# A transformer block and a mixed second block on one core: the order of small TensorE jobs between the weight projections

**Profile.** How to read it: one execution, slowest core, us unless ns; L and a number is a source line. 1 busy time by engine, 2 the same in 40 slices (tenths; PEclk the granted TensorE clock), 3 DMA queues, 4 the chain that set the end, 5 groups by cost and what they waited for, 6 DMA issues and landing times.

```text
span 1835.7 us, 26806 instructions
## 1 busy us (share of the span) xinstructions
PE 1782.7 (97%) x10594; PEld 1596.0 (87%) x10594; DVE 1186.0 (65%) x1551; ACT 1019.7 (56%) x1391; POOL 127.5 (7%) x212
## 2 busy tenths in 40 slices
PE   7999999999999999999999999999999869989998
PEld 7988888888989888888899888999999758889997
DVE  5856676667657566665777765766657856466654
ACT  6854556454677555744565855654456135554544
POOL 5000000000000000000000001300016700000000
PEclk9999999999999999999999999999999989989999
DMA  9546555566665555556566553666665115346663
GB/s 289 165 145 175 164 166 155 174 193 196 196 183 150 161 162 166 160 172 188 181 213 177 167 184 115 175 186 187 187 186 175 54 46 159 116 140 185 188 188 115
DMA packets 161948, 306.76 MB, mean 167 GB/s; under 512 B 12346, under 2 KB 16356, under 8 KB 161696
## 3 DMA queue, kind: packets, MB, share of 16 engines
q1 hardware_dynamic: 158928, 298.91, 54.2%
q0 software_dynamic: 2896, 6.15, 1.0%
HBM read 303.97 MB, written 1.05 MB: 166 GB/s over the span
## 4 chain that ended last, share of the span: by engine, by line
PE 88%; DVE 5%; ACT 3%; POOL 1%; DMA 1%; issue 1%; SPq 0%; DVEq 0%; ACTq 0%
PE bank L1572 49%; PE bank L1590 29%; PE bank L1955 2%; DVE h_lo L1037 1%; PE bank L1602 1%; DVE weights_lo L997 1%; POOL arena L519 1%; PE bank L1875 1%; ACT weights_hi L539 1%; PE bank L1620 1%; POOL spatial_weights L516 0%; DVE bank L1456 0%; PE bank L1630 0%; ACT arena L842 0%; DMA weights_raw<-in_w_in_dram 0%
## 5 line engine op out<-in xcount | busy, mean ns | idle before, releaser
L997 DVE TENSOR_TENSOR weights_lo<-weights_raw,weights_hi 128x1024 fp32r<-128x1024 f32 x560 | 673.4, 1230 | 458.1 <-ACT weights_hi L539 455.1
L539 ACT ACTIVATE weights_hi<-weights_raw 128x1024 fp32r<-128x1024 f32 x560 | 577.9, 1056 | 459.6 <-DMA weights_raw<-in_w_in_dram 174.3
L1590 PE MATMUL bank<-h_hi,weights_hi 128*128 128x256 f32 x1504 | 428.5, 285 | 4.9 <-DVE h_lo L1037 3.0
L1590 PE MATMUL bank<-h_hi,weights_lo 128*128 128x256 f32 x1504 | 426.8, 284 | 0.0
L1590 PE MATMUL bank<-h_lo,weights_hi 128*128 128x256 f32 x1504 | 426.7, 284 | 0.0
L1572 PE MATMUL bank<-weights_hi,h_hi 128*128 128x512 f32 x928 | 365.3, 394 | 8.1 <-ACT arena L971 6.6
L1572 PE MATMUL bank<-weights_hi,h_lo 128*128 128x512 f32 x928 | 362.1, 390 | 0.0
L1572 PE MATMUL bank<-weights_lo,h_hi 128*128 128x512 f32 x928 | 361.9, 390 | 0.0
L1572 PE MATMUL bank<-weights_hi,arena_parts 128*128 128x512 f32 x928 | 293.9, 392 | 4.1 <-DVE weights_lo L997 2.6
L1590 PEld LDWEIGHTS bank<-h_hi,weights_hi 128*128 128x128 f32 x1504 | 289.8, 193 | 7.4 <-DVE h_lo L1037 2.4
L1590 PEld LDWEIGHTS bank<-h_hi,weights_lo 128*128 128x128 f32 x1504 | 289.9, 193 | 0.5
(11 more groups left out here) (303 smaller groups left out, 1516.8 us busy)
## 6 DMA issues: line engine op xcount, KB each, us to landing
weights_raw<-in_w_in_dram SPq DMA_DIRECT2D x224, 512.0 KB, 3.6
weights_raw<-in_f_w_up_dram SPq DMA_DIRECT2D x96, 512.0 KB, 3.9
weights_raw<-in_f_w_down_dram SPq DMA_DIRECT2D x48, 512.0 KB, 3.7
weights_raw<-in_w_up_dram SPq DMA_DIRECT2D x40, 512.0 KB, 3.7
weights_raw<-in_c_w_pw_dram SPq DMA_DIRECT2D x24, 512.0 KB, 3.7
weights_raw<-in_ab_w_in_dram SPq DMA_DIRECT2D x20, 512.0 KB, 3.6
weights_raw<-in_w_mem_kv_dram SPq DMA_DIRECT2D x16, 512.0 KB, 3.7
weights_raw<-in_w_out_dram SPq DMA_DIRECT2D x16, 512.0 KB, 3.8
```

The lines of the kernel that those rows point to most:

```text
L539: nc.scalar.activation(w_hi[:, q % SPLIT, 0:w], raw[:, n % RAW, 0:w], ACT.Copy).then_inc(hi_done, 1)
L997: tt(w_lo[:, n % RAW, 0:w], raw[:, n % RAW, 0:w], w_hi[:, q % SPLIT, 0:w].bitcast(F32), ALU.subtract)\
L1590: ins = mm(bs[i][:, j, :], wp[:, kk, f * P:(f + 1) * P], sp_[:, 2 * u + kk, :], start=first and u == us[0] and kk == 0 and n == 0 and j == ...
```

**Starting point.**

- median of 3 runs: 1837.52 us (1836.38 to 1838.66)
- the profiled execution: its time, its span: 1837.52 us, 1835.7 us
- TensorE busy (PE): 1782.7 us, 97%
- VectorE busy (DVE): 1186.0 us, 65%
- ScalarE busy (ACT): 1019.7 us, 56%
- granted TensorE clock, mean: 0.985 of full speed
- moved by DMA: 306.76 MB, 167 GB/s

**Reference program.**

```python
def stick_breaking(q, k, v):
    z = einsum(q, k) * scale
    log_keep = where(valid, -softplus(z), 0.0)
    later = cumsum(log_keep, axis=3, reverse=True) - log_keep
    w = where(valid, exp(log_sigmoid(z) + later), 0.0)
    return einsum(w, v)

def mlstm(q, k, v, i_pre, f_pre):
    bcum = cumsum(log_sigmoid(f_pre), axis=-1)
    g = bcum + cummax(i_pre - bcum, axis=3)
    ...

def cross_attn(x, mem, norm, mem_norm, wq, wk, wv, wo):
    q = rms_norm_2(x, norm) @ wq
    m = rms_norm_2(mem, mem_norm)
    k, v = m @ wk, m @ wv
    p = softmax(q k^T / sqrt(XA_HD))
    return (p @ v) @ wo

def rg_lru(x, w_gx, b_gx, w_ga, b_ga, lam):
    gate_x, gate_a = sigmoid(x @ w_gx + b_gx), sigmoid(x @ w_ga + b_ga)
    a = exp(-C_RG * gate_a * softplus(-lam))
    h = scan(a, sqrt(1 - a * a) * (gate_x * x))
```

**Modification.** In the first block's layers, the projections sbz and (in the second layer) mv are moved ahead of the transposes of the normalised memory, and the mLSTM's stabiliser tiles (mle, mld) are moved ahead of the projection mlv and, in the first layer, mk. ScalarE's order follows, and the bank table with it. Ahead of the transposes of the normalised tokens, L1 and AB now run two units of a memory projection instead of three, and the other two behind them. In the cross-attentions the last unit of v moves from before the transposes of the first two heads' weights to behind the scores of the last head; the two banks of v are held until those scores and not until the second output tile. Several places at which ScalarE or VectorE had to have split a given number of weight units (`past`) are lowered by two or left out.

```diff
@@ -211,8 +211,8 @@
         ORDER = {}
         for l in range(DEPTH):
             ORDER[f"L{l}"] = ((pick("cols", 0) if l == 0 else two("mk")) + four("hT") + (pick("cols", 1) if l == 0 else []) + two("sbq", "sbk") + pick("mlif", 0)
-                              + two("sbv") + four("memT") + two("sbz") + (two("mv") if l else []) + four("sbs") + two("mlq", "mlk") + four("sbw") + two("mlv")
-                              + (two("mk") if l == 0 else []) + pick("mle", 0) + four("mld") + two("sby", "mlo", "mlz")
+                              + two("sbv", "sbz") + (two("mv") if l else []) + four("memT", "sbs") + two("mlq", "mlk") + four("sbw") + pick("mle", 0) + four("mld") + two("mlv")
+                              + (two("mk") if l == 0 else []) + two("sby", "mlo", "mlz")
                               + (two("mv", "cols2") if l == 0 else []) + four("mls") + two("rtq", "rtk") + pick("mln", 0)
                               + two("mly", "rtv", "rtz", "gmu", "gmv", "rqT", "rkT", "gmz") + four("rts")
                               + pick("wsT", 0) + two("xaq", "rty", "xaz", "gmy") + four("xas") + GATES(0) + four("xap")
@@ -242,7 +242,7 @@
                     BEFORE[stage, name, i] = last.get(b)
                     if name in HELD.values() or (stage[0] == "X" and name == "v"):
                         held.add(b)
-                    if (stage[0], name, i) == ("X", "oT", 1):
+                    if (stage[0], name, i) == ("X", "s", 3):
                         held -= {PLACE[stage, "v", 2], PLACE[stage, "v", 3]}
                 PLACE[stage, name, i] = b
                 last[b] = (stage, name, i)
@@ -659,6 +659,16 @@
                     whole_norm(rows_of(17), "mem")
                 for t in range(NT):
                     copy(tok(2)[:, t, :], "sbv", t, ACT.Copy, f"sbv{t}")
+                for t in range(NT):
+                    copy(tok(3)[:, t, :], "sbz", t, ACT.Silu, f"sbz{t}")
+                if l == 0:
+                    act.wait_ge(vec_done, after_vec("trig.in"))
+                    link(nc.scalar.activation(trig[:, :, :, :], arena[:, 4, 0:256].rearrange("p (a t n) -> p a t n", a=2, t=2),
+                                              ACT.Sin), "trig")
+                else:
+                    for t in range(NT):
+                        copy(tok(5)[:, t, :], "mv", t, ACT.Copy, f"mv{t}")
+
                 for i in range(4):
                     b = halves(filled("memT", i))
                     past("memT", 3, 2 + i)
@@ -669,16 +679,6 @@
                             k = 2 * i + j
                             link(nc.scalar.activation(M_HL["L0"][0][:, k, :], b[:, j, :], ACT.Copy, scale=cols[:, 8 + k:9 + k]),
                                  f"m_hi{k}")
-                if l == 0:
-                    act.wait_ge(vec_done, after_vec("trig.in"))
-                    link(nc.scalar.activation(trig[:, :, :, :], arena[:, 4, 0:256].rearrange("p (a t n) -> p a t n", a=2, t=2),
-                                              ACT.Sin), "trig")
-                for t in range(NT):
-                    copy(tok(3)[:, t, :], "sbz", t, ACT.Silu, f"sbz{t}")
-                if l:
-                    for t in range(NT):
-                        copy(tok(5)[:, t, :], "mv", t, ACT.Copy, f"mv{t}")
-
                 sbr = sec(13, 2)
                 log_exp_table()
                 if l:
@@ -707,11 +707,6 @@
                     e = sbr[:, h * TRI:(h + 1) * TRI]
                     act.wait_ge(vec_done, after_vec(f"sblog{h}"))
                     link(nc.scalar.activation(e, e, ACT.Exp), f"sbw{h}")
-                for t in range(NT):
-                    copy(tok(8)[:, t, :], "mlv", t, ACT.Copy, f"mlv{t}")
-                if l == 0:
-                    for i in range(2):
-                        copy(feat(4)[:, 2 * i:2 * i + 2, :], "mk", i, ACT.Copy, f"mk{i}", view=halves)
                 b = filled("mle")
                 link(nc.scalar.activation(st[:, 2, :], b[:, 0:8], ACT.Exp))
                 link(nc.scalar.activation(st[:, 3, :], b[:, 8:16], ACT.Copy), ("free", "mle", 0), "mlem")
@@ -725,6 +720,11 @@
                 for name, s in (("mlq", 11), ("mlk", 12)):
                     act.wait_ge(vec_done, after_vec(name + ".conv"))
                     link(nc.scalar.activation(sec(s), sec(s), ACT.Silu), name)
+                for t in range(NT):
+                    copy(tok(8)[:, t, :], "mlv", t, ACT.Copy, f"mlv{t}")
+                if l == 0:
+                    for i in range(2):
+                        copy(feat(4)[:, 2 * i:2 * i + 2, :], "mk", i, ACT.Copy, f"mk{i}", view=halves)
                 for t in range(NT):
                     copy(tok(9)[:, t, :], "mlo", t, ACT.Sigmoid)
                 for t in range(NT):
@@ -842,10 +842,10 @@
                         link(nc.scalar.activation(feat(s, 2)[:, ft, :], b[:, j, :], ACT.Sigmoid, bias=cols2[:, c + ft:c + ft + 1]),
                              *([("free", name, i), f"{name}{i}"] if j else []))
             for k in range(KD):
-                past("gx", 3, 4 + k // 3)
+                past("gx", 3, 2 + k // 3)
                 link(nc.scalar.activation(feat(10, 2)[:, k, :], feat(16, 2)[:, k, :], ACT.Tanh, scale=lam[:, 3, k:k + 1]))
             for k in range(KD):
-                past("gx", 3, 6 + (k + 1) // 3)
+                past("gx", 3, 4 + (k + 1) // 3)
                 link(nc.scalar.activation(feat(16, 2)[:, k, :], feat(16, 2)[:, k, :], ACT.Exp, scale=lam[:, 2, k:k + 1]),
                      *([f"a{k // 4}"] if k % 4 == 3 else []))
             for i in range(4):
@@ -1067,13 +1067,11 @@
                 c1_ = 6.28125
                 c2_ = float(np.float32(np.round((2 * np.pi - c1_) * 2 ** 20) / 2 ** 20))
                 c3_ = float(2 * np.pi - c1_ - c2_)
-                past("mlif", 0, 5)
                 link(stt(r, n, -c1_, ang, ALU.mult, ALU.add))
                 link(stt(r, n, -c2_, r, ALU.mult, ALU.add))
...
                 PI = 3.1415925
                 link(ts(cs[:, 1], r, PI, -PI, ALU.min, ALU.max))
-                past("mlif", 0, 6)
                 link(ts(r, r, float(np.pi / 2), None, ALU.add))
                 link(ts(n, r, float(np.pi), float(-2 * np.pi), ALU.is_gt, ALU.mult))
                 link(tt(r, r, n, ALU.add))
@@ -1365,7 +1363,6 @@
                 for k in range(4 * n, 4 * n + 4):
                     link(nc.vector.tensor_tensor_scan(feat(10, 2)[:, k, :], feat(16, 2)[:, k, :], feat(8, 2)[:, k, :], 0.0,
                                                       ALU.mult, ALU.add))
-                past("v", 1, 2 + n)
                 dve.wait_ge(act_done, after_act(f"gate{n}"))
                 link(tt(sec(10 + n), sec(10 + n), sec(n), ALU.mult), f"ya{n}")
             for n in range(2):
@@ -1642,14 +1639,14 @@
                     end(nc.tensor.transpose(b[:, 0:8], rows2[0:8, 0:P], ident[0:8, 0:8]), "cols")
                 else:
                     pe.wait_ge(vec_done, VC.at("n_lo3", "L0"))
-                    proj_F("mk", src=M_HL["L1"], us=(0, 1, 2), last=False)
+                    proj_F("mk", src=M_HL["L1"], us=(0, 1), last=False)
                 norm_T()
                 if l == 0:
...
                     end(nc.tensor.transpose(b[:, 0:104], rows[0:104, :], ident[0:104, 0:104]), "cols", 1)
                 else:
-                    proj_F("mk", src=M_HL["L1"], us=(3,), first=False)
+                    proj_F("mk", src=M_HL["L1"], us=(2, 3), first=False)
                 proj_F("sbq", ready="h_lo%d")
                 proj_F("sbk")
                 w = gate_unit()
@@ -1660,13 +1657,13 @@
                                  start=k == 0 and n == 0, stop=k == KD - 1 and n == 2)
                 used(ins, ("mlif", 0))
                 proj_T("sbv")
+                proj_T("sbz")
+                if l:
+                    proj_T("mv", src=M_HL["L1"])
                 m = rows_of(17 if l else 6)
                 pe.wait_ge(vec_done, VC.at("mem.n1"))
                 for i in range(4):
                     turn("memT", i, m)
-                proj_T("sbz")
-                if l:
-                    proj_T("mv", src=M_HL["L1"])
                 pe.wait_ge(act_done, SC.at("sbk1"))
                 for h in range(H):
                     scores("sbs", h, feat(0), feat(1))
@@ -1681,9 +1678,6 @@
                     mm(b[:, 0:S], con(C_TRI), e[:, 0:S], start=False, stop=False, skip_group_check=True)
                     mm(b[:, P:S], ones, e[:, S:TRI], start=False, stop=False, skip_group_check=True)
                     end(mm(b[:, S:TRI], con(C_TRI), e[:, S:TRI], start=False, stop=True, skip_group_check=True), "sbw", h)
-                proj_T("mlv")
-                if l == 0:
-                    proj_F("mk", src=M_HL["L0"], ready="m_lo%d")
                 pe.wait_ge(vec_done, VC.at("mlrows"))
                 b = begin("mle")
                 for n, r in enumerate((3, 2)):
@@ -1702,6 +1696,9 @@
                     diagonals = b[:, :].rearrange("p (c s) -> p c s", c=2)[:, :, 0:P]
```

(9 more changed lines are left out.)

**Outcome.** New time over old: 1.011, so slower.

| | before | after |
|---|---|---|
| median | 1836.95 us (1833.99 to 1838.66, 4 runs) | 1857.02 us (1855.85 to 1857.64, 4 runs) |
| span of the profiled execution | 1835.7 us | 1853.8 us |
| TensorE busy | 1782.7 us | 1784.1 us |
| sum of TensorE's listed waits | 45.5 us | 62.2 us |
| at half clock, without the stretch at the very end | 51.2 us | 54.6 us |

The changed kernel is slower: ratio 1.011, 95% interval 1.0096 to 1.0124, or 20 us. TensorE has the same work. Half clock stands for a granted clock of 0.50, the lower of TensorE's two levels (1.2 and not 2.4 GHz). The two last lines, from the waits and from the clock records of the trace, account for the span: 16.7 us more of waits, and 3.4 us more at half clock, which delays TensorE by half of that, 1.7 us; together 18.4 us, and the span grew by 18.1.

What follows compares the result with a forecast made beforehand. TensorE, busy 97% of the span, was taken to bound the kernel, so reordering only opens or closes idle gaps. Losses of +8.7 us and gains of -4.5 us gave about +4.2 us: 1841.8 us, range 1835.5 to 1847.

Steps and rivals of the forecast that it cites:

- +8.7 us of losses: New TensorE idle: +3.5 us ahead of two normalisations, +4.5 us at the mld tiles in layer 0, +0.7 us in the second layer.
- -4.5 us of gains: Attentions' v move covering 1.6 us, fewer gate-activation splits saving most of 2.6 us, later memory transposes about 0.8 us.
- the later memory transposes: Transposes of the normalised memory, moved later: about 0.8 us saved, an estimate from their 0.6 us wait.
- the fewer weight splits in the mixer: Fewer weight splits among the gate activations: may save most of 2.6 us of TensorE's waits for weights' low parts.
- the stabiliser tiles: mld tiles take the oldest banks, still read by VectorE: +4.5 us in layer 0, +0.7 us in the second layer.
- the norms: Second layer and mixer: two units end before normalised tokens are ready, about 1.9 us each, less 0.2 us: +3.5 us.
- The attentions: Moving the v unit in both attentions covers the 1.6 us that TensorE waited for h_lo.

**Why the prediction was wrong.**

The prediction was 1841.8 us (1837.5 + 4.2, which is 1841.7) with a range to 1847; the time was 1857.0. The direction was right, the size was not: of +8.7 us of losses and -4.5 us of gains, the losses came larger and most of the gains came with the other sign. Two steps failed. The gains that were counted for the later memory transposes (0.8 us) and the fewer weight splits in the mixer (what is left of the 4.5 us, 2.1) were losses, of 4.1 to 5.1 us and of 3.6 to 4.6 us when each was put back alone. And the losses at the stabiliser tiles and the norms were priced by TensorE's idle time alone, 5.2 and 3.5 us, and measured 7.0 to 8.0 and 5.1 to 6.2 us. The lower figure of each pair is the fall of the distance to the kernel before that ran beside, the higher one is against the changed kernel's 1857.0 us.

**The main cause.** TensorE's work is the same (1784.1 us busy, 1782.7 before), but it waits more: 62.2 us of listed waits against 45.5. Three parts of the change put a TensorE job ahead of inputs or banks that ScalarE and VectorE deliver no earlier, and a fourth lets the weight splits come later. Each part put back alone in the changed kernel returned a share of the 20.1 us: the stabiliser tiles 8.0 us, the weight units ahead of the norms 6.2, the memory transposes with their splits 5.1, the mixer's weight splits 4.6. All four put back together, which leaves the attention part alone on the kernel before, returned 22.7 us, to 1834.3 us. So the four parts together are the cause, and no single one is. Only for the first do the timing intervals of a single return lie apart; for the others the vanished waits carry the reading, and the four together are far clear of noise.

**The stabiliser tiles: right in the mechanism, too small.** The prediction had the tiles wait in layer 0 because they take the banks of mlq and mlk, and VectorE still reads those of mlk: +4.5 us, and +0.7 in the second layer. The waits are there, 3.1 and 1.6 us, at the tiles that take the banks of mlk. TensorE ran at half clock from 101.4 to 111.6 us, from the first of the waits on, which stretched the following 48 matmuls from 10.93 to 12.50 us. The price was 7.0 to 8.0 us; the trace with the tiles put back has 5.4 us less of waits and 3.4 us less at half clock, worth 1.7 us. The idle was counted about right, though both engines came later than in the kernel before (TensorE by 6.1 us, VectorE's convolution by 4.8); the clock behind it was not counted. With VectorE's convolution moved ahead of the four weight splits (4.6 us) in its queue and the banks left as they were, the waits fell from 4.7 to 1.6 us and the time to 1854.0 us. So the wait needs both, the bank that comes up next and the splits ahead of its reader; in the first layer a part of the fall is TensorE's own later arrival, by 1.8 us.

**The norms: right in the mechanism, too small.** The prediction said that two units end before the normalised tokens exist; 1.9 us idle at each of two places, less a weight wait, made +3.5 us. The waits were 2.4 and 2.0 us, the transposes in layer 1 then took 3.49 us at half clock (1.91 us with the third unit back), and putting the third unit back returned 5.1 to 6.2 us.

**The memory transposes: wrong sign.** The prediction counted only the transposes' own wait of 0.6 us, which goes, and took 0.8 us of gain from it. It did not ask what the freed place costs: without the transposes ahead of it, and without VectorE's split among the angle operations, sbz reached its second unit before the low part existed (2.21 us idle, then 3.4 us at half clock); and the transposes, now next to the scores, hold the bank that mlq takes next, so mlq waits 2.28 us for VectorE's reads. Putting this back returned 4.1 to 5.1 us where a cost of 0.8 had been forecast. Its interval overlaps that of the changed kernel, and its profiled execution was no shorter, so the sign rests on the 4.1 us of waits that went and on the return of all four parts together.

**The mixer's splits: wrong sign.** Fewer splits ahead were to save most of 2.6 us of waits for low parts, the longest of 2.0 us behind the scans. That one shrank only to 1.6 us, and the gate projection waited 3.8 us for the low parts that had been there before. With the old numbers put back that wait vanished and the time fell by 3.6 to 4.6 us: the early splits were what had the gate projection's weights ready.

**The attentions: right sign, by luck.** The prediction took 1.6 us of waits for h_lo as gained. They went, but two of 1.2 us came, of the value products for ScalarE's copies of the transposed weights, and each attention took 0.3 to 0.4 us longer. Alone on the kernel before, the part still gained 3.2 us: in its trace 10.2 us less ran at half clock, worth 5.1 us, most of it in the last feed-forward stage, where nothing was changed. Why the half clock there is shorter stays open.

For the change, and for the attention part alone, the half clock fits its price: half of the difference in time at half clock plus the difference in listed waits gives 18.4 us for the first (span +18.1) and -3.4 us for the second (span -3.4). The Trainium skill, "TensorE: Matmul & The Clock Gate", section "Terms", puts the penalty at about the throttled time times one minus the granted ratio. By that rule, at 0.50, these traces agree. It fits less well with the memory transposes put back: 13.7 us more at half clock and 4.1 us less of waits make +2.7 us against the changed kernel, and the span is 0.6 us longer.

**What to carry to other kernels.**

Before moving a TensorE job earlier, list for its inputs and for its bank what stands ahead of them in the other engines' queues, and what the job it leaves behind will now reach too early: here transposes that waited 0.6 us had kept away 4.5 us of weight and bank waits. In a kernel that is 97% busy on TensorE, work split ahead of need is a buffer, and two units less of it brought the wait of 3.8 us here: take it away only where the trace shows that it is never used. Price a new wait with the matmuls that run at half clock behind it, not by its idle time alone.

**What was unexpected of the hardware.**

In the changed kernel the granted clock fell to 0.50 at several of the new waits: for 3.4 us behind the 2.2 us of sbz, for 10.2 us from the two of 1.6 and 1.5 us at the tiles on, for 3.4 us behind the 2.35 us at the transposes of layer 1. Half of each such stretch is lost, so a wait could cost twice its length and more. It is no rule: behind the 2.28 us at mlq and the 2.0 us at the mixer's transposes the clock stayed at 1.00. And over the whole span the time at half clock grew by only 3.4 us, as stretches of the kernel before (at 119 and 184 us) are not there in the changed one. The same unchanged stage, the last feed-forward, ran 10.2 us at half clock in one kernel and 3.4 in another; such a difference alone, worth some 3 us of 1837, is as large as the gain of the attention part.
